# Layer 0's second dense product on split operands, norm sums on four column groups, and first weights split ahead of a norm

**Profiler page.** The page is one execution under the profiler, slowest core; times in us unless marked ns, Lnnn a source line. Parts: engine busy times, 40 slices in busy tenths (PEclk is TensorE's granted clock), DMA queues, the critical chain, the costliest instruction groups (busy, mean ns, idle before and its releaser), DMA issues.

```text
span 3248.8 us, 52537 instructions
## 1 busy us (share of the span) xinstructions
PE 2728.0 (84%) x23151; PEld 2360.0 (73%) x23151; DVE 1630.4 (50%) x2119; ACT 1089.9 (34%) x1323; POOL 42.1 (1%) x44
## 2 busy tenths in 40 slices
PE   7879898957678799999879898938678399999995
PEld 5669885846568699977669875837668278888884
DVE  6642364456643422200242454465553378888885
ACT  6641102531112311100131102521112367777773
POOL 0000000000000100000000000000000100000001
PEclk9889857977778899999989757967779699999997
DMA  8922100000002322211112100000000389999994
GB/s 327 370 90 78 53 1 3 1 1 3 2 10 76 140 74 77 71 62 63 52 40 72 46 1 3 1 0 3 2 4 1 120 354 395 399 395 400 391 389 177
DMA packets 63107, 385.54 MB, mean 119 GB/s; under 512 B 6640, under 2 KB 12720, under 8 KB 21808
## 3 DMA queue, kind: packets, MB, share of 16 engines
q1 hardware_dynamic: 53296, 343.95, 27.5%
q0 software_dynamic: 5328, 19.40, 1.6%
q10 hardware_dynamic: 4272, 19.06, 1.5%
HBM read 356.01 MB, written 26.38 MB: 118 GB/s over the span
## 4 chain that ended last, share of the span: by engine, by line
PE 77%; DVE 12%; ACT 5%; DMA 2%; DVEq 2%; issue 1%; POOL 0%; ACTq 0%; SPq 0%; POOLq 0%
PE ps L500 16%; PE ps L1086 12%; PE ps L504 8%; PE ps L1013 6%; PE ps L1090 6%; PE ps L645 3%; PE ps L741 2%; PE ps L752 2%; ACT hi_r L1154 1%; PE ps L854 1%; DVE raw_r L1560 1%; PE ps L852 1%; PE ps L563 1%; PE ps L553 1%; PE ps L840 1%
## 5 line engine op out<-in xcount | busy, mean ns | idle before, releaser
L500 PE MATMUL ps<-work_r,work_r 128*128 128x320 f32 x3328 | 519.5, 314 | 85.0 <-DVE work_r L1586 85.0
L500 PEld LDWEIGHTS ps<-work_r,work_r 128*128 128x128 f32 x3328 | 500.8, 192 | 86.9 <-ACT work_r L1154 44.3
L1154 ACT ACTIVATE work<-ps 128x256 f32<-128x256 f32 (+9 forms) x479 | 199.9, 454 | 985.5 <-PE ps L865 180.1
L1086 PE MATMUL ps<-hi_r,sw_r 128*128 128x512 f32 x1632 | 397.6, 397 | 18.2 <-ACT hi_r L1154 11.3
L1086 PEld LDWEIGHTS ps<-hi_r,sw_r 128*128 128x128 f32 x1632 | 309.4, 191 | 82.9 <-issue 18.9
L1154 ACT ACTIVATE hi_r<-ring 128x2048 fp32r<-128x2048 f32 x152 | 284.5, 1906 | 80.1 <-PE ps L1090 62.0
L504 PE MATMUL ps<-work_r,work_r 128*128 128x320 f32 x1664 | 260.9, 309 | 0.0
L2070 DVE TENSOR_TENSOR raw_r<-ring,hi_r 128x2048 fp32r<-128x2048 f32 x104 | 233.6, 2288 | 38.3 <-ACT hi_r L1154 38.3
L504 PEld LDWEIGHTS ps<-work_r,work_r 128*128 128x128 f32 x1664 | 248.3, 188 | 0.0
L2070 DVE TENSOR_TENSOR raw_r<-work,hi_r 128x2048 fp32r<-128x2048 f32 x100 | 224.7, 2288 | 35.9 <-ACT hi_r L1154 35.9
L1154 ACT ACTIVATE work_r<-ring 128x1024 fp32r<-128x1024 f32 x108 | 113.5, 1055 | 297.6 <-PE ps L504 272.6
(11 more groups left out here) (321 smaller groups left out, 3687.4 us busy)
## 6 DMA issues: line engine op xcount, KB each, us to landing
ring<-stream_d SPq DMA_DIRECT2D x217, 1024.0 KB, 6.1
work<-stream_d SPq DMA_DIRECT2D x100, 1024.0 KB, 8.2
moe_x<-work POOLq DMA_DIRECT2D x17, 512.0 KB, 5.6
work<-moe_x SPq DMA_DIRECT2D x17, 512.0 KB, 10.2
moe_y<-work ACTq DMA_DIRECT2D x17, 512.0 KB, 8.0
sw<-sw_d ACTq DMA_DIRECT2D x2, 2336.0 KB, 10.2
x<-x_in ACTq DMA_DIRECT2D x1, 2560.0 KB, 10.7
y<-x SPq DMA_DIRECT2D x5, 512.0 KB, 3.5
```

What stands on the lines that cost most here:

```text
L500: mm(out, stat(hi, k), mov(x_, k, i), start=(k == 0 and x_ == 0), stop=False)
L1086: mm(ps[:, bank, :], a[:, k * P:(k + 1) * P], moving(w_, k), start=(k == 0 and a is hi), stop=False)
L1154: return act(dst, src, ACT.Copy)
```

**Starting point.**

- median of 3 runs: 3250.05 us
- profiled execution, its own time: 3250.48 us
- its span in the trace: 3248.8 us
- mean granted TensorE clock: 0.867 of full
- busy: TensorE, VectorE, ScalarE: 84%, 50%, 34%
- chain that ended last: TensorE, VectorE, ScalarE: 77%, 12%, 5%

**Computes.**

```python
def rms_norm(x, w):
    xf = x.astype(jnp.float32)
    y = xf * lax.rsqrt(jnp.mean(xf * xf, axis=-1, keepdims=True) + EPS)
    return (y * w.astype(jnp.float32)).astype(x.dtype)

def swiglu(h, w1, w3, w2):
    return (jax.nn.silu(h @ w1) * (h @ w3)) @ w2

def mixing_sublayer(x, l, shift, scale, gate, P, cache):
    h = rms_norm(x, nw[0]) * (1 + scale) + shift
    proj = h @ P['w_in'][l]
    ...
    o = jnp.concatenate([o_hg, o_mla, o_rw], axis=-1) @ P['w_out'][l]
    x = x + gate * rms_norm(o, nw[1])

def channel_sublayer(x, l, shift, scale, gate, P):
    h = rms_norm(x, nw[2]) * (1 + scale) + shift
    if l % 2 == 0:
        f = swiglu(h, P['ffn_w1'][j], P['ffn_w3'][j], P['ffn_w2'][j])
    else:
        f = moe_swiglu(h, ...)
    return x + gate * rms_norm(f, nw[3])
```

**Patch.** The second dense product of layer 0 takes split operands: 22 parts of 8 weight blocks go through the two split buffers, ScalarE and VectorE split the 22 blocks of activations as well (12 during the up products, 10 at the start of the down product), and TensorE makes three float32r products. The norm sums go to four column groups of 32 columns, each with 160 tokens, so that the mean, square root and reciprocal work on 128x160; a second set of four products with ones (32 rows each) spreads the factors over all partitions in PSUM, and VectorE scales from there. Some of the sums are moved: those of the first norm into the last 8 steps of the modulation, 4 of 8 of the norm behind the output projection into that projection, 6 of 8 of the norm behind the down product into it. The first weight pair of the two products behind a norm is split before or during the norm. The load of layer 1's small weights moves behind the down product's norm. The core of the diff:

```diff
-SQUARES = (F0, 24, F0, H0)
+SQUARES = (H0, 24, F0, H0)
...
+QUARTER = T // 4
...
+DOWN_PARTS = KF * KD // 8
+G_EARLY = 12
+G_SLOTS = (47, 49, 50, 51, 52, 53)
+DOWN_END = [(KF * (o + 1) - 1) // 8 for o in range(KD)]
...
+        def g_high(k):
+
+            if k < 6:
+                return slot_r(G_SLOTS[k])
+            if k < G_EARLY:
+                return SR[:, (k - 6) * T:(k - 5) * T]
+            return slot_r(k + 26 if k < 14 else k - 14)
+
+        def down_square(k):
+
+            return sw[:, 6 * T:7 * T] if k < KD - 1 else slot(0)
...
+        norm_factor = slot(53)[:, 0:QUARTER]
+
+        def fours(ap):
+            return ap.rearrange("p (g t) -> p g t", g=4)
...
@@ @block.tensor @@
...
+                    if g >= DEPTH * MOD_PAIRS - KD:
+                        k = g - (DEPTH * MOD_PAIRS - KD)
+                        last = norm_sum(0, 0, k, slot(SQUARES[0] + k))
+                last.then_inc(S("n_sum"), 1)
                 turn(DEPTH * MOD_PAIRS - 1)
+                norm_spread(0, 0)
 
             def norm_sums(l, w):
 
-                src = SQUARES[w]
-                for k in range(KD):
-                    pe.wait_ge(S("n_sq"), at("n_sq", l, w * KD + k + 1))
-                    for hf in range(2):
-                        last = mm(ps[:, 4 + hf, 0:HALF], ones, slot(src + k)[:, hf * HALF:(hf + 1) * HALF],
-                                  start=(k == 0), stop=(k == KD - 1))
+                for k in range(2 * (OUT_PAIRS - 2) if w == 1 else 0, KD):
+                    last = norm_sum(l, w, k, slot(SQUARES[w] + k))
+                last.then_inc(S("n_sum"), 1)
+                norm_spread(l, w)
+
+            def norm_sum(l, w, k, squares):
+
+                pe.wait_ge(S("n_sq"), at("n_sq", l, w * KD + k + 1))
+                for g in range(4):
+                    last = mm(ps[32 * g:32 * g + 32, 4 * (w % 2), 0:QUARTER], ones[:, 0:32],
+                              squares[:, g * QUARTER:(g + 1) * QUARTER], start=(k == 0), stop=(k == KD - 1))
+                return last
+
+            def norm_spread(l, w):
+
+                pe.wait_ge(S("n_ms"), at("n_ms", l, 2 * w + 2))
+                for g in range(4):
+                    last = mm(ps[:, 3 + g, 0:QUARTER], ones[32 * g:32 * g + 1, :], norm_factor[32 * g:32 * g + 1, :],
+                              start=True, stop=True)
                 last.then_inc(S("n_sum"), 1)
...
+                    if t >= 2:
+                        for k in range(2 * t - 4, 2 * t - 2):
+                            norm_sum(l, 1, k, slot(SQUARES[1] + k))
...
-                pe.wait_ge(S("ff_g"), at("ff_g", l, KF))
-                for o in range(D // P):
-                    u, a = o % 2, a0 + o // 2
-                    pe.wait_ge(acc_free[u], a)
-                    for k in range(KF):
-                        sub = o * KF + k
-                        n = n0 + sub // 16
-                        if sub % 16 == 0:
-                            take(n)
-                        base = (n % RING) * PAIR + (sub % 16) * P
+                s0 += UP_PAIRS
+
+                def out(o, hf):
+                    return ps[:, 2 * (o % 2) + hf, 0:HALF]
+
+                def g_half(k, x_, hf):
+                    return (g_high(k), slot_r(16 + k))[x_][:, hf * HALF:(hf + 1) * HALF]
+
+                for i in range(DOWN_PARTS):
+                    u = i % 2
+                    pe.wait_ge(w_hi[u], s0 + i // 2 + 1)
+                    hi, lo = part(u, 0), part(u, 1)
+                    for j in range(8):
+                        o, k = divmod(8 * i + j, KF)
+                        if o == 0:
+                            pe.wait_ge(S("ff_lo"), k + 1)
+                        if k == 0:
+                            pe.wait_ge(acc_free[o % 2], a0 + o // 2)
+                        for x_ in range(2):
+                            for hf in range(2):
+                                mm(out(o, hf), hi[:, j * P:(j + 1) * P], g_half(k, x_, hf),
+                                   start=(k == 0 and x_ == 0), stop=False)
+                    pe.wait_ge(w_lo[u], s0 + i // 2 + 1)
+                    for j in range(8):
+                        o, k = divmod(8 * i + j, KF)
                         for hf in range(2):
-                            last = mm(ps[:, 2 * u + hf, 0:HALF], ring[:, base:base + P],
-                                      slot(16 + k)[:, hf * HALF:(hf + 1) * HALF],
-                                      start=(k == 0), stop=(k == KF - 1))
+                            last = mm(out(o, hf), lo[:, j * P:(j + 1) * P], g_half(k, 0, hf),
+                                      start=False, stop=(k == KF - 1))
                         if k == KF - 1:
-                            last.then_inc(acc_done[u], 1)
-                        if sub % 16 == 15:
-                            pair_is_used()
+                            last.then_inc(acc_done[o % 2], 1)
+                    mm(ps[:, 7, 504:506], ident, cs[:, 0:2], start=True, stop=True).then_inc(S("dn_used"), 1)
+                    if u:
+                        pair_is_used()
+                    for o in range(KD - 2):
+                        if DOWN_END[o] == i - 3:
+                            norm_sum(l, 3, o, down_square(o)).then_inc(S("sq_used"), 1)
+                for o in range(KD - 2, KD):
+                    last = norm_sum(l, 3, o, down_square(o)).then_inc(S("n_sum") if o == KD - 1 else S("sq_used"), 1)
+                norm_spread(l, 3)
...
@@ @block.scalar @@
...
+            def g_split(k):
+
+                if k == 0:
+                    sc.wait_ge(S("xs_zero"), 16 * BLOCKS)
+                sc.wait_ge(S("ff_g"), k + 1 if k < G_EARLY else KF)
+                copy(g_high(k), slot(16 + k)).then_inc(S("ff_hi"), 1)
...
+                if w == 0 and l:
+                    split_pair(FIRST["in", l], acc0[l], split0[l])
+                elif w == 2 and l % 2 == 0:
+                    split_pair(FIRST["ffn", l], acc0[l] + IN_TILES // 2 + 1 + OUT_PAIRS, split0[l] + IN_PAIRS + OUT_PAIRS)
...
+                if l == 0 and w == 0:
+                    split_pair(FIRST["in", l], acc0[l], split0[l])
+                for k in range(KD if l == w == 0 else 0 if pre else KD - 1 if w == 3 else KD - 2, KD):
 
                     if w == 2:
                         sc.wait_ge(S("n_x"), at("n_x", l, k + 1))
                     elif w == 0 and l:
                         sc.wait_ge(S("n_x"), at("n_x", l - 1, KD + k + 1))
                     square(k, w)
-                sc.wait_ge(S("n_ms"), at("n_ms", l, w + 1))
-                act(slot(53), slot(53), ACT.Sqrt).then_inc(S("n_rt"), 1)
+                sc.wait_ge(S("n_ms"), at("n_ms", l, 2 * w + 1))
+                act(norm_factor, norm_factor, ACT.Sqrt).then_inc(S("n_rt"), 1)
...
+                    k = g - (DEPTH * MOD_PAIRS - KD)
+                    if k >= 0:
+                        if k == 0:
+                            sc.wait_ge(S("x_in"), 16)
+                        square(k, 0)
...
-                if l + 1 < DEPTH:
-                    sc.wait_ge(S("rw_done"), at("rw_done", l, 1))
-                    sc.dma_start(sw[:], sw_d[l + 1]).then_inc(S("sw_in"), 16)
...
+                        if 0 < j <= G_EARLY:
+                            g_split(j - 1)
                     a += UP_PAIRS
-                    for t in range(OUT_PAIRS):
-                        evict(t, a, 3)
+                    n0, s0 = n0 + UP_PAIRS, s0 + UP_PAIRS
+                    for i in range(DOWN_PARTS):
+                        n, u = n0 + i // 2, i % 2
+                        sc.wait_ge(pair_in[n % RING], 16 * (n // RING + 1))
+                        if i < 2:
+                            sc.wait_ge(acc_done[u], a)
+                        else:
+                            sc.wait_ge(S("dn_used"), i - 1)
+                        base = (n % RING) * PAIR + u * KD * P
+                        copy(part(u, 0), ring[:, base:base + KD * P]).then_inc(w_hi[u], 1)
+                        if i == 1:
+                            for k in range(G_EARLY, KF):
+                                g_split(k)
+                        for o in range(KD - 1):
+                            u = o % 2
+                            if DOWN_END[o] == i - 2 - u:
+                                if u == 0:
+                                    sc.wait_ge(acc_done[0], a + o // 2 + 1)
+                                    copy(halves(slot(F0 + o)), acc(0)).then_inc(acc_free[0], 1)
+                                sc.wait_ge(acc_free[u], a + o // 2 + 1)
+                                if o:
+                                    sc.wait_ge(S("sq_used"), o)
+                                act(down_square(o), slot(F0 + o), ACT.Square).then_inc(S("n_sq"), 1)
...
+                sc.dma_start(sw[:], sw_d[l + 1]).then_inc(S("sw_in"), 16)
...
@@ @block.vector @@
...
+                norm_factors(0, 0)
...
+            def ff_low(k):
+
+                ve.wait_ge(S("ff_hi"), k + 1)
```

(92 more changed lines are left out.)

**After the run.** The kernel now needs 2.7% less time.

The changed kernel takes 3161.45 us (median of 4 runs, 3156.99 to 3168.63), against 3249.97 us for the kernel before: a ratio of 0.9726 with a 95% interval of 0.9712 to 0.9740. The profiled execution took 3163.53 us, its span is 3161.9 us.

What follows compares the result with a forecast made beforehand. Where the change acts, TensorE or the norm's short serial chain was taken to set the end. The terms 30 + 16 + 18 + 13 + 11 = 88 us less gave 3162 us, range 3144 to 3184.

Steps and rivals of the forecast that it cites:

- the down product: Layer 0's second dense product: 22 parts in three float32r products take 162 us against 192.10, 30 us less.
- the sums behind three products: Norm sums, 8.73 us behind each product, fall to about 3, most moved, on four column groups: 16 us less.
- the narrow factors of six norms: Reciprocal 4.15 to about 1.1 us, mean and root 0.8 less, spread costs about 1: 3 us per norm, 18 us.
- the first weights of two products: Behind two norms, weight copy and first product overlap with the blocks as they come: 6.5 us each, 13 in all.
- the first norm: With its first product, 37.00 us: loses its sums, shows modulation vector arithmetic and weight split; about 11 us less.
- The other side: Up products: splits and zero-transfer wait starve TensorE, 4.5 us in each of 22 steps; 3279 us; slower had chance 0.02.

**Why the prediction was right, and where its steps missed.**

The change took 88.5 us off, 3249.97 to 3161.45, almost all of which stands in the stretches that it touches: 86.3 us there, of 86.9 us between the two profiled spans. The forecast was 88 us less, from five terms: 30 us for the down product, 16 for the sums behind three products, 18 for the narrow factors of six norms, 13 for the first weights of two products, 11 for the first norm. The traces show 26.9, 20.5, 17.9, 11.7 and 9.3 us. The total was so close partly by luck: the sums gave more than was forecast, and three other terms less.

**The main cause is the cheaper norm, more than the cheaper product.** By the stretches the norms gave 47.7 us (20.5 + 17.9 + 9.3), the down product 26.9 and the first weights 11.7. With whole sums and factors on 640 columns put back the kernel took 3208.76 us, 47.3 us more than the changed kernel, and in its trace about 42 us stand where the column groups act; with the float32 down product put back alone it took 3192.89 us, 31.4 us more; with the first weights split behind the norm again, 3174.90 us, 13.5 us more.

**The step that failed: that the sums are cheaper because most are moved into the products.** The forecast gave 16 us for the sums behind three products, "with most of them moved" and on four column groups. In fact only two of eight lie inside an output projection: the next two stand in its loop, but behind its last product, and six sums run behind its end in the changed kernel. With all eight put behind the projections and behind the modulation, on column groups, the first scaling still came 5.45 us after the projection's end, and the kernel took 3162.21 us; only the first norm lost, 2.4 us. What made the sums cheap is the column groups. Behind layer 0's output projection, the kernel before and the changed kernel (start us, us, engine, line, operation, tiles and forms, count, idle time before and what ended it):

```profile
1035.96 8.86 PE L553 MATMUL ps<-work,const 128*128 128x320 f32 x32
...
1036.96 1.36 ACT L1158 ACTIVATE work<-work 128x640 f32<-128x640 f32 x2 [6.02 <-DVE work L2159]
...
1044.86 0.82 DVE L1590 TENSOR_SCALAR work<-ps 128x640 f32<-128x640 f32 x1 [8.01 <-PE ps L553]
```

```profile
1033.29 0.82 DVE L2284 COPY work<-ps 128x640 f32<-128x640 f32 x1 [11.98 <-PE ps L524]
1033.30 1.29 PE L583 MATMUL ps<-work,const 128*32 128x160 f32 x32
...
1034.23 1.36 ACT L1220 ACTIVATE work<-work 128x640 f32<-128x640 f32 x2 [6.02 <-DVE work L2284]
...
1035.02 1.11 PE L583 MATMUL ps<-work,const 128*32 128x160 f32 x16 [0.42 <-ACT work L1220]
...
1036.19 0.32 DVE L1700 TENSOR_SCALAR work<-ps 128x160 f32<-128x160 f32 x1 [2.08 <-PE ps L583]
```

Before, eight whole sums took 8.86 us, 1.11 us each, and the mean (L1590) waited for them, 8.90 us behind the product's end. On column groups four sums take 1.29 us, about 0.32 us each, and the mean (L1700) comes 2.89 us behind it; what holds it there is the copy and the two squares of the last output tile, 0.82 us and 1.36 us, for which the last two sums wait. The stretches around the six norms lost 38.4 us (27.9 behind the three products, 10.6 ahead of three products); less the 17.9 us of the factors (next paragraph) that leaves 20.5 us for the sums, 18.7 of them behind the three products, where 16 were forecast. The Trainium skill, "TensorE: Matmul & The Clock Gate", section "Part 3: Packing small matmuls — row/col tiling", says that products on different tiles of the array run concurrently, and the trace agrees (1.11 against 0.32 us).

**The factors: right, 18 us forecast and 17.9 us measured.** The forecast was 3 us in each of six norms from the narrow reciprocal, mean and root less the spread. From the start of the mean to the first scaling the chain fell from 5.85 us in all six to between 2.55 and 3.27 us: the reciprocal fell from 4.15 to 1.15 us, the mean from 0.82 to 0.33, the root from 0.74 to 0.34, and the spread gave 0.6 to 1.0 us back. Reading the factors from PSUM in four pieces cost VectorE nothing: eight scalings took 5.93 us against 5.97.

**The down product: the mechanism was right, the size 3 us too large.** The forecast was 192.1 to 162 us by the step of 7.14 us for eight blocks; it measured 165.2 us. A part costs 7.26 or 7.49 us with its one or two marker products, so markers take some 5 us (11 x (7.26 + 7.49) - 22 x 7.14) instead of the 2 counted; the sums inside took about 0.4 us each, as counted. The splits did hide behind TensorE, which was busy for all 165.2 us. With float32 back the stretch was 195.0 us with the same sums inside. One float32 product takes 0.54 us (17.33 us for 32), one float32r product 0.15 us (7.14 us for 48), a ratio of 3.6, so three products of split operands beat one of float32. The Trainium skill, "FP8 and Floating Point Precision", section "TensorE Precision Notes", says that true float32 takes four passes through the array; the trace agrees nearly, with its 3.6.

**The first weights: 13 us forecast, 11.7 us by the traces, 10.2 us by undoing them, in the two stretches meant.** Ahead of layer 1's projection the 6.5 us forecast came in full (25.26 to 18.81 us); ahead of the up products 5.2 us came (25.27 to 20.02). At the first norm the split ahead has a price: the two splits hold the chain up (1.99 us on ScalarE ahead of the root, 2.36 us on VectorE ahead of the scaling), so that the scaling came 7.45 us after the modulation with them and 4.38 without. From there to the second part it took 20.9 us with them in the changed kernel and 24.2 without; in three runs that also split ahead there (the down product put back, whole sums put back, no sums moved) it took 18.8 us, with the low-weight pass at full granted clock. So at full clock 5.4 us are saved and 3.1 paid at that norm, a gain of 2.4 us, of which the clock took back 2.1 us (20.9 - 18.8) in the changed kernel's profiled execution.

**The first norm: 11 us forecast, 9.3 us measured.** The stretch behind the modulation lost 10.8 us, as expected, but the modulation ended 1.5 us later. The last eight steps, which now hold the squares on ScalarE, took 3.16 us each instead of 2.85, 2.5 us in all; a step still took 3.16 us with the sums taken out, so the squares lengthen it. The end of the modulation also differs between executions: with the modulation's code unchanged it came at 178.6 us with the down product put back and at 181.0 us with the weights split behind the norm, against 174.9 us here. So the 9.3 us are uncertain by some us.

**The other side, that splits and zero transfers starve the up products, did not show:** from the second part to the down product they took 307.5 us against 308.5.

**What to carry to other kernels.**

A sum over partitions by a matrix of ones leaves the same value on all 128 partitions, and here every operation behind it worked on all 640 columns; four column groups of 32 made the sum 3.5 times and the reciprocal 3.6 times cheaper, and the spread back cost 0.6 to 1.0 us. Do that before moving sums under a product: once they were cheap, moving them was worth nothing behind the output projections and 2.4 us at the first norm; for the sums inside the down product it was not tried. Where weights and activations have to be split ahead of a product, split the weights while the chain of the norm runs on another engine, and look at whether that engine has the room: at two norms it gave 10 us, at the third 2.4 us at best, as the split stood in the chain's way.

**What the runs showed of the hardware.**

The granted clock at the start of a product differed with the gaps before it, and took back part of what an earlier start gave. In the changed kernel, windows of the low-weight pass of the first product in layer 0's projection and in layer 1's:

```profile
199.40:203.10 3.70, 3.70 (x17) 3.70 (x17) 0.00 (x0) 0.00 (x0) 0.00 (x0) 0.59 0.00 0
1591.80:1594.10 2.30, 2.30 (x18) 2.30 (x17) 0.00 (x0) 0.00 (x0) 0.00 (x0) 1.00 0.00 0
```

The same 16 products took 3.7 us at a mean granted clock of 0.59 of 2.4 GHz, near the lower of the two levels (1.2 GHz), and 2.3 us at 1.00. Ahead of both passes TensorE had worked in short pieces, waiting between the blocks that came. Where the product started late and ran without gaps (the kernel before, and the one with the weights split behind the norm) the pass took 2.51 us from its first start to its last end at all three places in both. Where it started early, in pieces (the changed kernel and the runs with the down product put back, with whole sums put back and with the sums not moved), it took that in six of twelve cases and 2.9 to 4.3 us in the others: at the first norm 3.74 us in the changed kernel and 2.51 in the three others, in layer 1's projection 2.51 us in the changed kernel and 4.27 with the down product put back. So up to 1.8 us of what the early start gave went back into the clock in this pass; why it does so in one execution and not in another the runs do not settle.

Unchanged code also moved: the second half of layer 0's mixing took 276.8 us at a granted clock of 0.77 before and 282.7 us at 0.75 after, and that of layer 1 283.5 us and 279.4 us, both at 0.75. These differences of 4 to 6 us are as large as the spread of the changed kernel's runs (3157.0 to 3168.6 us), which is why the terms here are read from stretches and not from the times alone.
